# Moving the down-bias product behind the first expert's gate/up product

## What was changed

In the first expert's part of `round_pe`, the two `add_biases` products go from before the gate/up biases to behind both gate/up halves. The first gate/up half waits for the first half of the gather only, and the wait for the second half stands ahead of the second gate/up half.

```diff
                 pe.wait_ge(s_ready, 1)
                 gather(0, 2 * SLOTS)
                 gather(1, 2 * SLOTS, 3)
+                pe.wait_ge(bgu_in, 16)
+                biases(0)
+                gathered(0, False)
+                filled_pair(0, 1)
+                gate_up(0, 0, 0)
+                gathered(0, True)
+                filled_pair(1, 1)
+                gate_up(0, 1, 1)
                 add_biases(0)
                 add_biases(1)
-                pe.wait_ge(bgu_in, 16)
-                biases(0)
-                gathered(0, True)
-                filled_pair(0, 1)
-                gate_up(0, 0, 0)
-                filled_pair(1, 1)
-                gate_up(0, 1, 1)
                 for i in range(N_CHUNKS):
                     body(i * 2 + 1, 1, i + 1)
                     body(i * 2 + 2, 0, None, i)
```

## What the kernel has to compute

```python
def expert_block(args):
    tok, e = args
    xb = x_pad[tok]
    h = xb @ w_gu[e] + b_gu[e]
    g = jnp.minimum(h[:, ::2], SWIGLU_LIMIT)
    lin = jnp.clip(h[:, 1::2], -SWIGLU_LIMIT, SWIGLU_LIMIT)
    a = g * jax.nn.sigmoid(SWIGLU_ALPHA * g) * (lin + 1.0)
    return a @ w_dn[e] + b_dn[e]
...
return jnp.einsum('tk,tkd->td', gates.astype(y.dtype), y)
```

## The kernel as it stood

| what | value |
|---|---|
| median of 3 runs | 1642.26 us (1641.77 to 1644.99) |
| profiled execution: its time, its span | 1643.65 us, 1641.8 us |
| TensorE matmul busy | 1558.7 us (95%) |
| TensorE weight load busy | 931.3 us (57%) |
| VectorE busy | 556.4 us (34%) |
| ScalarE busy | 437.0 us (27%) |
| HBM read, mean rate over the span | 524.28 MB, 320 GB/s |
| chain that ended last | PE 75%, DMA 19%, DVE 4%, ACT 2% |

### Profiler output for the unedited kernel

The page is one execution under the profiler, slowest core; times in us unless marked ns, Lnnn a source line. Parts: engine busy times, 40 slices in busy tenths (PEclk is TensorE's granted clock), DMA queues, the critical chain, the costliest instruction groups (busy, mean ns, idle before and its releaser), DMA issues.

```text
span 1641.8 us, 22448 instructions
## 1 busy us (share of the span) xinstructions
PE 1558.7 (95%) x9426; PEld 931.3 (57%) x9426; DVE 556.4 (34%) x1088; ACT 437.0 (27%) x885; POOL 7.2 (0%) x17
## 2 busy tenths in 40 slices
PE   4999899999999999999999999999899999989998
PEld 2796684434434344343333333333299988789986
DVE  3747631111111111011111201111245564467774
ACT  3435621111011011011101101100245563356553
POOL 0000000000000000000000000000000100000000
PEclk9999999999999999999999999999999999989999
DMA  9325677999999999999999999999945533434530
GB/s 391 151 103 230 288 269 313 434 426 428 432 431 432 429 432 430 431 430 432 433 430 433 430 433 433 429 433 430 422 156 178 176 127 150 168 139 161 200 129 26
DMA packets 28308, 526.55 MB, mean 321 GB/s; under 512 B 3027, under 2 KB 6099, under 8 KB 7588
## 3 DMA queue, kind: packets, MB, share of 16 engines
q1 hardware_dynamic: 24944, 519.58, 75.8%
q10 hardware_dynamic: 2772, 4.22, 1.0%
q0 software_dynamic: 512, 1.57, 0.4%
HBM read 524.28 MB, written 1.08 MB: 320 GB/s over the span
## 4 chain that ended last, share of the span: by engine, by line
PE 75%; DMA 19%; DVE 4%; ACT 2%; issue 1%; SPq 0%; ACTq 0%; DVEq 0%
PE ps L635 73%; DMA ring<-in_w_down 15%; DMA ring<-in_w_gate_up 1%; DMA ring<-in_second 1%; DMA ring<-in_first 1%; PE ps L763 1%; DMA arena<-in_ctxT 1%; PE ps L954 0%; DVE ring_r L1757 0%; PE ps L947 0%; PE ps L1161 0%; ACT arena L1573 0%; DVE hx_lo L1764 0%; DVE arena L1770 0%; DVE arena L2213 0%
## 5 line engine op out<-in xcount | busy, mean ns | idle before, releaser
L635 PE MATMUL ps<-ring,arena 128*64 128x512 f32 (+1 forms) x3840 | 706.7, 532 | 23.0 <-DMA ring<-in_w_down 13.6
L635 PEld LDWEIGHTS ps<-ring,arena 128*64 128x64 f32 (+1 forms) x3840 | 235.2, 132 | 439.9 <-issue 398.8
L635 PE MATMUL ps<-arena 128*128 128x128 f32 (+8 forms) x1732 | 306.1, 411 | 20.9 <-DVE arena L2225 7.3
L635 PEld LDWEIGHTS ps<-arena 128*128 128x128 f32 (+3 forms) x1732 | 178.8, 179 | 148.7 <-issue 127.3
L635 PE MATMUL ps<-arena_r,w_high 128*128 128x256 f32 x1360 | 247.8, 285 | 0.0
L1997 DVE TENSOR_SCALAR arena<-ps 128x512 f32<-128x512 f32 x32 | 22.1, 692 | 572.4 <-PE ps L635 572.4
L635 PEld LDWEIGHTS ps<-arena_r,w_high 128*128 128x128 f32 x1360 | 212.2, 192 | 2.9 <-issue 1.7
L635 PE MATMUL ps<-arena_r,ring_r 128*128 128x256 f32 x680 | 192.3, 283 | 0.0
L2080 DVE TENSOR_TENSOR ring_r<-ring,w_high 128x1024 fp32r<-128x1024 f32 x120 | 142.4, 1221 | 97.1 <-ACT w_high L1542 97.1
L1482 ACT ACTIVATE arena<-ps 128x256 f32<-128x256 f32 x32 | 12.3, 384 | 453.6 <-PE ps L947 453.6
L1542 ACT ACTIVATE w_high<-ring 128x1024 fp32r<-128x1024 f32 x120 | 121.3, 1054 | 37.7 <-PE ps L635 32.6
(11 more groups left out here) (216 smaller groups left out, 1039.4 us busy)
## 6 DMA issues: line engine op xcount, KB each, us to landing
ring<-in_w_gate_up SPq DMA_DIRECT2D x64, 4096.0 KB, 19.2
ring<-in_w_down SPq DMA_DIRECT2D x30, 4096.0 KB, 18.1
ring<-in_second SPq DMA_DIRECT2D x32, 2048.0 KB, 7.8
ring<-in_first SPq DMA_DIRECT2D x18, 2048.0 KB, 16.8
ring<-in_w_down SPq DMA_DIRECT2D x8, 1024.0 KB, 18.0
arena<-in_memory SPq DMA_DIRECT2D x4, 1024.0 KB, 10.8
ring<-in_second SPq DMA_DIRECT2D x2, 1024.0 KB, 4.8
arena<-in_xT SPq DMA_DIRECT2D x1, 1024.0 KB, 7.9
```

What stands on the lines that cost most here:

```text
L635: return nc.tensor.matmul(out_, lhsT, rhs, start=start, stop=stop, **kw)
```

## On the chip

The edit hardly moved the run time (+0.43%).

| | before | changed |
|---|---|---|
| median of 6 runs each | 1642.38 us (1641.71 to 1646.87) | 1651.11 us (1650.08 to 1652.26) |
| ratio, 95% interval | | 1.0043 [1.0033, 1.0054] |
| profiled execution: time, span | 1643.65 us, 1641.8 us | 1650.85 us, 1649.0 us |
| TensorE matmul busy | 1558.7 us | 1560.4 us |
| chain that ended last | PE 75%, DMA 19% | PE 70%, DMA 24% |

The changed kernel is slower by 8.7 us in the medians, by 7.1 us by the ratio (5.4 to 8.9 us by its interval) and by 7.2 us between the two traces.

What follows compares the result with a forecast made beforehand. The prediction took a full weight stream to bound the expert phase: 7.2 us of later start plus up to 1.2 us for rows, together 7.2 to 8.4 us, giving 1650.2 us (1648.3 to 1652.3 us, 8 times in 10).

Steps and rivals of the forecast that it cites:

- The times of the step: First expert: gate/up starts at 252.4 us, rows leave about 269.8 us, first weight load about 270.2 us, 7.2 us later.
- The predicted sum: Later start of the weight stream plus rows ahead of it: 7.2 to 8.4 us, not given back by a full stream.
- The rows ahead of the weights: Sync queue: 0.52 MB of rows ahead of the weights cost 1.2 us at 431 GB/s, part perhaps hidden in queue start-up.
- The strongest way to the other side: Expert phase: TensorE sets the pace, some 7 us of slack swallows the delay, about 1642 us; within 0.2%: chance 0.06.
- A start that sets the end: Expert phase: a weight stream full from first load to last, whose start sets its end; 7.2 us later start.
- The work on TensorE: First expert on TensorE: the change moves work, the bias product of about 3.3 us, and removes none.

## Looking back

### Why the prediction was right, and where its reasoning was off

**The main cause.** The change makes the kernel slower because the sync engine waits for the bias product before it loads the rows, and issues all further expert weights behind that load. With the bias product behind gate/up, the first weight load goes out at 270.18 us instead of 262.96 us. The stream then takes as long as before (863.3 against 863.0 us from the first load to one near the end of the experts), so the end moves with its start: 7.5 us at that late load, 7.2 us at the end of the trace, 8.7 us in the medians (7.1 us by the ratio). With that hold put into the kernel before, and TensorE's program untouched, the time was 1651.32 us, 7.6 us above the kernel before. With the stream held further, until the first half of the second expert's gate/up product had ended (17.5 us expected), it was 1661.66 us, 17.95 us above (11.8 to 18.7 us by the interval).

**The times of the step.** The prediction put the start of gate/up at 252.4 us, the rows load near 269.8 us and the first weight load near 270.2 us. They were 251.91, 269.47 and 270.18 us. The predicted time of 1650.2 us (1648.3 to 1652.3) is 0.9 us under the measured 1651.11 us. The predicted sum of 7.2 to 8.4 us lies between the 7.1 us of the ratio and the 8.7 us of the medians.

**The rows ahead of the weights.** The prediction priced 0.52 MB of rows, now in front of the weights, at up to 1.2 us, part of it hidden. Most was hidden: the first weight load landed 12.5 us after its issue instead of 12.2 us. Inside a full stream the same rows cost about what was priced: with TensorE's old order and only the rows load moved there, a late weight load went out 1.0 us later, and the median rose by 2.0 us (0.8 to 3.8 us by the interval).

**The slack.** The strongest way to the other side was that loads land about 7 us before TensorE needs them and that this slack takes up the delay. The slack is there, 5.6 us at the first down load, and it delays the harm: TensorE waited 2.2 us at that load, and 7.0 us for weights in all before 720 us. But it is not free time. In the kernel before, the time from issue to landing of a down load grows from 14.1 us near 301 us to as much as 18.0 us by 600 us and 21.8 us in the late experts, so the stream, a little slower than TensorE, uses this slack up itself: TensorE first waits for a weight load near 729 us. After that the end is the stream's, and the hold comes out in full.

**A start that sets the end.** The prediction read the expert phase as a stream that is full from its first load. That holds for a later start, not for an earlier one. With TensorE's new order and no hold, the stream started 5.0 us earlier, but the third load had to wait for a buffer that TensorE freed only 1.4 us earlier and landed 3.5 us ahead of the kernel before, and by the fifth load the head start was gone (landing at 315.2 us in both). Why the fourth and fifth loads came slower stays open. My own expectation for that kernel was 1640.2 us, or 1642 us if buffers hold the stream back; it took 1646.93 us, 3.2 us above the kernel before. The lost head start explains why it did not gain, the rows in the full stream about 1.0 us of the loss, and the rest was not seen in the trace.

**The work on TensorE.** The prediction took moved work as neutral. TensorE's busy time rose by 1.7 us (1558.7 to 1560.4), as the granted clock fell at the end of the bias product in its new place (0.50 from 270 to 272 us), and none of this shows in the chain of the changed kernel, since TensorE then waits for weights. Whether the new order costs something more is not settled. With the bias product between the two gate/up halves the stream started 0.6 us earlier than in the kernel before, yet the median was 4.3 us up (ratio 1.0031 [1.0019, 1.0043]), while its trace, of the shortest of six executions, shows 1.0 us at the late load. With the load of the rows moved behind the fifth expert's weights, so that the stream does not wait for the bias product, the new order came to a ratio of 1.0019 and the old to 1.0014. That shows no such cost, though the intervals leave room for a few us.

**The rate.** The stream moves 431 GB/s at a DMA share of 1.00. The Trainium skill, "DMA: Bandwidth & Descriptors", section "Where 436 GB/s comes from", gives 435.2 GB/s as the ceiling of the ports into SBUF. By that the stream is at its limit, and the trace agrees: 431 to 432 GB/s from 760 to 1000 us whichever way it started. The same section has the HBM side bind one core at about 358 GB/s for such loads, as half of what its stack gives two cores; here one core holds 431 GB/s, and the measurement decides.

### What to carry to other kernels

Before moving work on one engine, look for every wait on its completion, and for what stands behind that wait in the waiting engine's program: here a small load of rows, with the whole weight stream behind it in program order, mattered more than the moved work. Here a transfer stream that is full to the end turned each us of later start into about a us of time, although the first down load of the kernel before landed 5.6 us ahead of its use, so read the slack at the end of the phase and not at its start. An earlier start by 5.0 us was worth nothing here: ask whether the buffers for the next loads also come free earlier.

### What the hardware showed that was not expected

Where the bias product follows gate/up, TensorE's granted clock falls to the lower of its two levels at about its end. Windows of the changed kernel (stretch, its us, PE busy us and instructions, granted clock, DMA share, GB/s), below them one of the kernel before, in the bias product, and then one each with the bias product between the halves and with the new order and the rows load moved back:

```profile
266.00:268.00 2.00, 2.00 (x6) 1.00 0.00 0
...
269.00:270.00 1.00, 1.00 (x4) 0.66 0.00 0
270.00:272.00 2.00, 2.00 (x8) 0.50 0.71 168
...
273.00:275.00 2.00, 2.00 (x12) 1.00 1.02 442
```

```profile
252.00:254.00 2.00, 2.00 (x7) 1.00 0.06 20
```

```profile
262.00:264.00 2.00, 2.00 (x6) 0.50 0.65 150
```

```profile
268.00:271.00 3.00, 3.00 (x9) 0.50 1.14 492
```

The clock is at 0.50 from 270 to 272 us, 1.2 GHz of 2.4 GHz, although TensorE was busy through the stretches before. The bias product, whose matrices have 32 rows of contraction, ran ahead of that at 1.00 and had ended when the rows load left at 269.47 us; what ran at 0.50 were the products behind it, the second expert's gate/up biases. In the kernel before, with the gather ahead of it, the clock stayed at 1.00 through the same product and behind it, to 284 us. With the bias product between the halves the clock was at 0.50 from 262 to 264 us, in the second gate/up half, and with the rows load moved back it was there from 268 to 271 us. In neither did the stream wait for the end of both halves and the bias product, so the fall goes with the new place and not with the hold. The Trainium skill, "TensorE: Matmul & The Clock Gate", section "What's actually happening", says that a hardware block sets the clock by how busy the array has been. This trace does not agree in the plain sense of the word, as the matmul rows are busy for the whole of the stretch before the fall, though with 8 instructions in the 3 us from 266 to 269 us, in the bias product, against 64 in the 13 us before 265 us, in gate/up. Which property of the bias product let the clock fall was not tried.
